# A diffusion step on eight cores: modulation by quarters, zero states left out, key decay on ScalarE

## The chip, the cores and the metric

The kernel runs on all 8 cores of one Trainium2 chip, one program on different data, with no exchange between the cores. The metric is device time in microseconds of the slowest core. Each core has TensorE (PE, matmuls; its weight loads are shown as PEld), VectorE (DVE), ScalarE (ACT), GpSimd (POOL) and SyncE (SP), which only issues loads and stores. Each engine runs its own list of instructions in order; semaphores make it wait for others.

## The reference

One layer on tokens of 1,024 features. Cores 0 to 3 each take one sample of 1,024 noisy tokens and two prompts of 256 tokens, cores 4 to 7 six prompts. A core thus has 1,536 tokens, 12 chunks of 128; chunks 0 to 7 are group 0, chunks 8 to 11 (two prompts) group 1.

```
mod = silu(c) @ w_ada + b_ada                  # nine rows of 1,024: shift, scale, gate, three times
hh = rms(x, g0) * (1 + mod1) + mod0;  x += 0.5 * mod2 * rms(swiglu(hh, w_ffn1), g1)
hh = rms(x, g2) * (1 + mod4) + mod3;  q, k, v, g, u, vs, gates = hh @ w_in
# retention, chunks of 128, forward and backward, a state S (128 x 256) for each of 4 heads
o = (q k^T * decay mask) v + (q * q_dec) S
S = S * chunk_dec + (k * k_dec)^T v
# group norm of o, times silu(g); beside it a gated MLP on u and vs; both gated and summed by w_out
x += mod5 * rms(y, g3);  then a second feed-forward like the first, with mod6 to mod8
```

Samples start from cached states, prompts from a state of zeros. Outputs are all tokens and the final states of the prompts.

## The kernel before

The order of the work is written out by hand in `order(on)`: it calls `on(name, ...)` for each step, and each of the five engine programs (`pe_prog`, `act_prog`, `dve_prog`, `pool_prog`, `sp_prog`) has a function for the steps in which it takes part. So all engines follow one list, each in order, and a step's place in the list decides what stands behind it on every engine. There is no planner and there are no costs.

Weights come in slots of 128x2048 (1 MB of f32 in memory, 0.5 MB of bf16 on chip) into a ring of 12 (`Wt`). POOL issues them all (`weights()`, L1237), in the order of their first use on TensorE; the next load of a slot waits in POOL's own list until TensorE has finished with what is in it. SP issues the loads and stores of tokens and rows. PSUM has 8 banks, given out in turn by `banks.take`, or fixed ones by `banks.give`.

The steps that the change touches:

- **Start.** SP loads token chunk 0, then the small tables and `quad`, waits for the last weight of modulation row 1 and loads chunks 1 to 3, waits for the first weight of row 0 and loads 4 to 7. TensorE spreads three rows (`RG`, `RA`, `RB`) over 128 partitions with f32 matmuls of one row, then `ada0` multiplies silu(c), repeated 128 times, by the weights of rows 1 and 0: eight slots, eight matmuls of 256 columns each. VectorE makes gain `RA` and shift `RB` of them. `sq` squares a chunk on ScalarE (L804) and raises the sum to -0.5 on POOL (L1245, L1248); `pre` applies gain (L1013) and shift (L1019) to a whole chunk; `T` transposes it on TensorE (L598), and ScalarE copies it to `hT` (L813). `ada(r)` computes row r once more for both conditions, as two rows, on VectorE (L1000, L1006) and by SP through `rows_s` in memory; from there it is spread over the partitions for later use.
- **First feed-forward.** `hid(L, j, t)`: block j (128 hidden features, two matmul groups of eight, 128x512) for token tile t (four chunks). It waits for the four chunks of `hT`. ScalarE takes silu (L834), VectorE multiplies (L1052). Blocks 0 to 3 of tile 0 come first, then the rest of tiles 0 and 1, then tile 2.
- **Keys, group 0.** After the feed-forward's output (`y`, `y3`, `post`) come `K(0,7)` down to `K(0,0)`: eight matmuls for k, sixteen for v. VectorE rotates k (rope, L1059 to L1070) and multiplies it by the backward decay (L1084) into `kw`; ScalarE copies v (L840). `UB(c)`: four matmuls decayed k by v (`outer`); ScalarE casts the state before (L856), VectorE adds to it (`state`, L1093, four steps). Between them stand `sq`, `pre` and `T` of chunks 8 to 11.
- **Output, a chunk at a time.** `q` (rope in two parts, `q` and `qa`), `kq` (transposes, L672; copy, L861), `uf` (forward state), `g`, `sc` (scores, mask), `o` (three matmuls a head: scores by v, query by forward state, query by backward state), `norm`, `rg`, `rgT` (L708). POOL decays k forward in its part of `q` (L1276).
- **Output projection and keys, group 1.** `W(0,c)` for c = 0 to 7 with `post(1,c)`, `sq`, `pre` and `T` of the second feed-forward; `K(1,11)` stands after c = 2, `K(1,10)` after c = 6, `K(1,9)` and `K(1,8)`, the four `UB` and two blocks of the second feed-forward behind the loop. VectorE copies k (L1081) and decays it. Prompts 8-9 and 10-11 start from zeros: their old state is multiplied by a factor that is 0, and the matmuls and casts with it run all the same.

## Time and profile before

| what | value |
|---|---|
| median of 2 runs | 1289.79 us (1289.58 to 1290.0) |
| profiled execution, time | 1290.33 us |
| its span, core 3 (slowest; all: 1282.6 to 1288.7) | 1288.7 us |
| TensorE busy | 1213.9 us (94%) |
| VectorE, ScalarE, POOL busy | 564.1 (44%), 379.2 (29%), 222.1 (17%) |
| chain that ended last | PE 86%, DVE 4%, DMA 3%, ACT 2%, issue 2%, POOL 1% |

The chain is followed back from the last instruction to what released each step; its shares say which engine set the end. In the page's 40 slices of 32 us TensorE is at 5 tenths in the first, at 9 nearly everywhere else.

### The profile page before, as it was taken

What the parts mean: (1) busy time and instruction counts of PE and PEld (TensorE: products, weight loads), DVE (VectorE), ACT (ScalarE), POOL (GpSimd) and SP (SyncE); (2) the same over time, 40 slices, a digit from 0 to 9 for tenths busy, and PEclk for the clock granted to TensorE, in tenths of its full rate; (3) what the DMA queues carried; (4) which work ended last, traced back from release to release, by engine and by line L of the source; (5) the groups of instructions that cost most, each with busy time, mean ns of one, the idle gap of its engine ahead of it and who ended that gap; (6) DMA issues with size and microseconds to landing.
All of it is one profiled execution on the core that took longest, in us unless ns stands there. A gap on an engine that the chain in (4) does not pass through costs nothing.

```text
span 1288.7 us, 17684 instructions; the slowest of 8 cores (1282.6 to 1288.7 us)
## 1 busy us (share of the span) xinstructions
PE 1213.9 (94%) x6321; PEld 579.3 (45%) x6321; DVE 564.1 (44%) x865; ACT 379.2 (29%) x557; POOL 222.1 (17%) x395
## 2 busy tenths in 40 slices
PE   5499999999999889999999988998999999999997
PEld 2244444444444444554444434554444444444443
DVE  4445122221443786987533486466435221121232
ACT  3333111111221434883211254362123211111111
POOL 2210111110112222342000242222112010000000
PEclk8599999999999998999999999999999999999999
DMA  8991799988236945039353569779966373331332
GB/s 146 221 204 30 117 169 172 167 145 190 95 119 151 197 116 125 17 73 201 66 87 66 115 165 199 128 136 162 157 132 151 83 128 51 56 56 50 116 114 98
DMA packets 44987, 160.17 MB, mean 124 GB/s; under 512 B 5779, under 2 KB 5979, under 8 KB 44894
## 3 DMA queue, kind: packets, MB, share of 16 engines
q0 software_dynamic: 27312, 97.66, 46.0%
q1 hardware_dynamic: 15862, 55.10, 13.9%
q10 hardware_dynamic: 1728, 6.29, 1.3%
q8 instruction: 52, 0.85, 0.3%
q14 instruction: 33, 0.27, 0.1%
HBM read 231.44 MB, written 25.24 MB: 199 GB/s over the span
## 4 chain that ended last, share of the span: by engine, by line
PE 86%; DVE 4%; DMA 3%; ACT 2%; issue 2%; POOL 1%; ACTq 0%; DVEq 0%; POOLq 0%
PE ps L516 85%; DMA sb_W<-w_all 3%; PE ps L598 1%; DVE sb_t L1013 1%; DVE sb_Sb L1093 1%; DVE sb_xn L1019 1%; PE ps L672 0%; POOL sb_W L1237 0%; POOL sb_rst L1248 0%; ACT sb_Sfbf L870 0%; ACT sb_U L856 0%; PE ps L708 0%; POOL sb_rst L1245 0%; DVE sb_t L1038 0%; ACT sb_xn L878 0%
## 5 line engine op out<-in xcount | busy, mean ns | idle before, releaser
L516 PE MATMUL ps<-sb_hT,sb_W 128*128 128x512 bf16 x2688 | 596.7, 381 | 3.8 <-ACT sb_hT L813 3.8
L516 PEld LDWEIGHTS ps<-sb_hT,sb_W 128*128 128x128 bf16 x2688 | 261.7, 98 | 314.5 <-issue 10.1
L516 PE MATMUL ps<-sb_W,sb_U 128*128 128x512 bf16 (+1 forms) x1312 | 286.4, 380 | 18.2 <-DMA sb_W<-w_all 17.2
L1052 DVE TENSOR_TENSOR sb_U<-sb_tmp,ps 128x512 bf16<-128x512 f32 x132 | 90.6, 687 | 317.3 <-PE ps L516 298.9
L516 PEld LDWEIGHTS ps<-sb_W,sb_U 128*128 128x128 bf16 x1312 | 129.8, 100 | 168.6 <-issue 21.1
L1237 POOL DMA_DIRECT2D sb_W<-w_all x186 | 100.6, 550 | 594.6 <-PE ps L516 571.7
L516 PE MATMUL ps<-sb_W,sb_hT 128*128 128x512 bf16 x768 | 179.3, 390 | 14.0 <-DVE sb_Sb L1093 5.1
L834 ACT ACTIVATE sb_tmp<-ps 128x512 f32<-128x512 f32 x132 | 79.0, 598 | 328.4 <-PE ps L516 320.5
L516 PEld LDWEIGHTS ps<-sb_W,sb_hT 128*128 128x128 bf16 x768 | 75.1, 100 | 103.7 <-issue 24.8
L1038 DVE SCALAR_TENSOR_TENSOR sb_t<-ps,sb_rst,sb_RG 128x1024 f32<-128x1024 f32 x35 | 44.9, 1284 | 146.9 <-POOL sb_rst L1248 146.1
L827 ACT ACTIVATE sb_junk<-ps 128x1024 bf16<-128x1024 f32 x35 | 35.9, 1025 | 197.0 <-PE ps L516 197.0
L516 PE MATMUL ps<-sb_U,sb_W 128*128 128x512 bf16 x384 | 86.8, 379 | 0.6 <-DVE sb_W L1180 0.6
L1245 POOL TENSOR_SCALAR sb_rst<-sb_ssq 128x1 f32<-128x1 f32 x72 | 20.7, 287 | 347.6 <-ACT sb_junk L827 208.9
L913 ACT ACTIVATE sb_tmp<-ps 128x512 f32<-128x512 f32 x48 | 28.6, 598 | 126.3 <-PE ps L516 126.0
L516 PEld LDWEIGHTS ps<-sb_U,sb_W 128*128 128x128 bf16 x384 | 37.5, 98 | 46.2 <-issue 1.1
L1248 POOL TENSOR_TENSOR sb_rst<-sb_rst,sb_cols 128x1 f32<-128x1 f32 x72 | 49.4, 686 | 10.7 <-POOL sb_rst L1245 0.2
L813 ACT ACTIVATE sb_hT<-ps 128x1024 bf16<-128x1024 bf16 x36 | 36.8, 1022 | 47.9 <-PE ps L598 47.8
L1204 DVE TENSOR_TENSOR sb_tmp<-sb_tmp,ps 128x512 f32<-128x512 f32 x24 | 16.5, 687 | 67.3 <-PE ps L516 67.3
L1041 DVE TENSOR_TENSOR sb_xb<-sb_xb,sb_t 128x1024 f32<-128x1024 f32 x35 | 42.9, 1226 | 6.4 <-DVE sb_t L1038 6.4
L516 PE MATMUL ps<-sb_U 128*128 128x256 bf16 (+1 forms) x240 | 37.2, 264 | 3.4 <-ACT sb_xb L900 1.2
L598 PE MATMUL ps<-sb_identB,sb_xn 128*128 128x128 bf16 x288 | 23.6, 229 | 14.2 <-DVE sb_xn L1019 14.2
L1019 DVE TENSOR_TENSOR sb_xn<-sb_t,sb_RB 128x1024 bf16<-128x1024 f32 x28 | 34.3, 1226 | 4.3 <-DVE sb_t L1013 2.7
(141 smaller groups left out, 756.7 us busy)
## 6 DMA issues: line engine op xcount, KB each, us to landing
sb_W<-w_all POOLq DMA_DIRECT2D x186, 512.0 KB, 10.9
xs<-sb_xb SPq DMA_DIRECT2D x24, 512.0 KB, 2.9
sb_xb<-xs SPq DMA_DIRECT2D x24, 512.0 KB, 4.2
sb_U<-x_in SPq DMA_DIRECT2D x12, 512.0 KB, 20.6
sb_xb<-x_in SPq DMA_DIRECT2D x12, 512.0 KB, 5.4
y_out<-sb_xb SPq DMA_DIRECT2D x11, 512.0 KB, 2.9
sb_RG<-rows_s SPq DMA_DIRECT2D x7, 512.0 KB, 8.0
st_out<-sb_Sb ACTq DMA_DIRECT2D x6, 512.0 KB, 9.1
```

Source lines behind the costliest of these rows:

```text
L516: ins = pe.matmul(out, lhsT=lhsT, rhs=rhs, start=start, stop=stop)
L598: ins = pe.transpose(out=out[:, k * 128:(k + 1) * 128], in_=src[:, k * 128:(k + 1) * 128], identity=identB[:])
L813: a.activation(out=hT[:, :, cidx * 128:(cidx + 1) * 128], in_=src.rearrange("p (k q) -> p k q", q=128), func=AF.Copy).then_inc(*m.up("act_ ...
L827: a.activation(out=two(junk[:]), in_=pair(b), func=AF.Square, scale=1.0 / 32, accum_out=ssq[:, n:n + 1]).then_inc(*m.up("act_tile", ("post ...
L834: a.activation(out=tmp3[:, i, :], in_=ps[:, banks.at(("a_ps", L, j, t)), :], func=AF.Silu).then_inc(*m.up("act_tile", ("silu", L, j, t)))
L913: a.activation(out=tmp3[:, i, :], in_=ps[:, banks.at((f"g{nm}_ps", e, t)), :], func=AF.Sigmoid).then_inc(*m.up("act_tile", (f"sig_{nm}", e ...
L1019: v.tensor_tensor(out=xn[:, n % 2, :], in0=t1[:], in1=RB_(L, cidx)[:], op=ALU.add).then_inc(*m.up("dve_tile", ("xn", L, cidx)))
L1038: v.scalar_tensor_tensor(out=two(t1[:]), in0=pair(b), scalar=rst[:, n:n + 1], in1=two(RG[:]), op0=ALU.mult, op1=ALU.mult).then_inc(*m.up(" ...
L1041: v.tensor_tensor(out=x, in0=x, in1=t1[:], op=ALU.add).then_inc(*m.up("dve_tile", ("x", L, cidx)))
L1052: v.tensor_tensor(out=hidden[:, j, t * 512:(t + 1) * 512], in0=tmp3[:, i, :], in1=ps[:, banks.at(("b_ps", L, j, t)), :], op=ALU.mult).then ...
L1237: g.dma_start(out=Wt[i % NSLOT][:], in_=w_all[WIDX[key]]).then_inc(*m.up(f"w{i % NSLOT}", ("w", name), step=16))
L1248: g.tensor_tensor(out=col, in0=col, in1=half[:, 0:1], op=ALU.pow).then_inc(*m.up("pool_tile", done))
```

## The change

Five parts. (1) SP loads chunks 0 to 3 at once, then `quad`, and chunk 4 + i when weight i of the first feed-forward has landed. The bias row is added to the modulation by one f32 matmul of a row ahead of the eight (`mod`). Gain is applied to chunks 0 to 3 in place as soon as row 1 is there (`scale`); shift is added, and chunks transposed, by quarters of 256 features as each quarter of row 0 comes (`ada0(q)`, `Tq(q)`), and the first hidden block waits for two features blocks at a time. Five blocks of tile 0 come before tile 1. `ada(1)` stands ahead of that, `ada(0)` after the first block. (2) The backward decay of keys goes from VectorE to ScalarE, in four steps of 128 columns; in group 1 the copy of k too. (3) `post(0,11)` goes ahead of `K(0,7)`; `q(0,0)`, `q(0,1)` and `g(0,0)` go in between and behind the last keys of group 0, and POOL's forward decay is a step of its own (`kfw`). (4) Of group 1, chunks 11, 10, 9 stand in the loop of `W`, after c = 2, 4, 6, with `UB(11)` and `UB(10)`. (5) For chunks with a zero state (forward 8, 10; backward 9, 11) the cast, the decayed query and the four matmuls with it are left out, and the state after it is a copy from PSUM.

```diff
@@ -149,28 +149,34 @@
     on("setup")
     for c in range(4):
         on("sq", 0, c)
-    on("ada0")
-    on("pre", 0, 0)
+    on("ada1")
+    on("ada", 1)
     for c in range(4):
-        on("pre", 0, c + 1)
-        on("T", 0, c)
-        if c < 2:
-            on("ada", c)
-        on("sq", 0, c + 4)
-    for i, (j, t) in enumerate([(j, 0) for j in range(4)] + [(j, t) for j in range(8) for t in range(2) if j > 3 or t]):
-        if i < 3:
-            on("pre", 0, i + 5)
-        elif 11 <= i < 15:
+        on("scale", c)
+    for q in range(4):
+        on("ada0", q)
+        on("Tq", q)
+        if q == 1:
+            on("row", 1)
+    for i, (j, t) in enumerate([(j, 0) for j in range(5)] + [(j, t) for j in range(8) for t in range(2) if j > 4 or t]):
+        if 11 <= i < 15:
             on("pre", 0, i - 3)
         on("hid", 0, j, t)
+        if i == 0:
+            on("ada", 0)
+            on("row", 0)
         if i < 4:
-            on("T", 0, i + 4)
+            on("sq", 0, i + 4)
+            on("pre", 0, i + 4)
+        if 1 <= i < 5:
+            on("T", 0, i + 3)
         elif 12 <= i:
             on("T", 0, i - 4)
         if 7 <= i < 11:
             on("sq", 0, i + 1)
         if i == 11:
             on("ada", 2)
+            on("row", 2)
     for j in range(8):
         on("hid", 0, j, 2)
     for j in range(8, NJ):
@@ -178,6 +184,7 @@
             on("hid", 0, j, t)
         if j % 2 == 0 and j <= 18:
             on("ada", j // 2 - 1)
+            on("row", j // 2 - 1)
     for c in range(9):
         on("y", 0, c)
         if c >= 2:
@@ -200,8 +207,8 @@
     on("y3", 0, 3)
     on("post", 0, 10)
     on("y3", 0, 4)
+    on("post", 0, 11)
     on("K", 0, 7)
-    on("post", 0, 11)
     on("sq", 1, 9)
     on("pre", 1, 9)
     on("T", 1, 8)
@@ -218,15 +225,22 @@
     on("K", 0, 4)
     on("UB", 5)
     on("T", 1, 11)
-    for c in range(3, -1, -1):
+    for c in range(3, 0, -1):
         on("K", 0, c)
         on("UB", c + 1)
+    on("K", 0, 0)
+    on("q", 0, 0)
+    on("UB", 1)
+    on("qa", 0, 0)
     on("UB", 0)
+    on("kfw", 0, 0)
+    on("q", 0, 1)
+    on("g", 0, 0)
     for G in range(2):
         first, last = chunks(G)[0], chunks(G)[-1]
         blocks = [(e, t) for e in range(8) for t in tiles(G)]
         for i in range(first, last + 4):
-            if i <= last:
+            if i <= last and i > 1:
                 on("q", G, i)
             if first <= i - 2 <= last:
                 on("o", G, i - 2)
@@ -234,6 +248,8 @@
                 on("vs", G, first + 1)
             if i == last + 3:
                 on("u", G, *blocks[0])
+            if i <= last and i:
+                on("kfw", G, i)
             if first <= i - 1 <= last:
                 on("kq", G, i - 1)
                 on("uf", G, i - 1)
@@ -248,13 +264,13 @@
                 on("norm", G, i - 2)
             if i == last + 2 and G:
                 on("vs", G, first)
-            if first <= i - 1 <= last and G == 0:
+            if first < i - 1 <= last and G == 0:
                 on("g", G, i - 1)
             if first <= i - 1 <= last:
                 on("sc", G, i - 1)
             if first <= i - 2 <= last and G == 0:
                 on("vs", G, i - 2)
-            if i <= last:
+            if 0 < i <= last:
                 on("qa", G, i)
             if first <= i - 1 <= last and G:
                 on("g", G, i - 1)
@@ -290,23 +306,22 @@
                 on("post", 1, c)
                 if c >= 3:
                     on("T", 2, c - 3)
-                if c in (2, 6):
-                    on("K", 1, 11 if c == 2 else 10)
+                if c in (2, 4, 6):
+                    on("K", 1, 12 - c // 2)
+                    if c > 2:
+                        on("UB", 13 - c // 2)
             on("sq", 2, 6)
             on("pre", 2, 6)
             on("T", 2, 5)
+            on("K", 1, 8)
+            on("UB", 9)
             on("sq", 2, 7)
             on("pre", 2, 7)
-            on("UB", 11)
-            on("K", 1, 9)
+            on("hid", 2, 0, 0)
             on("T", 2, 6)
-            on("UB", 10)
+            on("UB", 8)
+            on("hid", 2, 1, 0)
             on("T", 2, 7)
-            on("hid", 2, 0, 0)
-            on("K", 1, 8)
-            on("UB", 9)
-            on("hid", 2, 1, 0)
-            on("UB", 8)
...
+        zero_f = lambda c_: c_ in (8, 10)
+        zero_b = lambda c_: c_ in (9, 11)
...
+            def mod(r, q, row, out, before, *names):
+
+                nm = ("ada", r, q)
+                w = W(nm)
+                for x in m.need("pe", ("ld_mod0",), ("onesf",), *before):
+                    pe.wait_ge(*x)
+                mm(out, onesf, row[0:1, q * 256:(q + 1) * 256], True, False)
+                for k in range(8):
+                    for x in m.need("pe", ("w", nm), ("cT128",)):
+                        pe.wait_ge(*x)
+                    mm(out, cT128[:, k, :], w[:, k * 256:(k + 1) * 256], False, k == 7, *(names if k == 7 else []))
...
+            def Tq(q):
+
+                for cidx in range(4):
+                    i = cidx // 2 if q == 3 else 0
+                    if cidx in (0, 2 * i):
+                        b, before = banks.take(("Tq_ps", q, i), ("hTq", q, i))
+                    out = ps[:, b, :].bitcast(BF16)
+                    for k in range(2):
+                        for w in m.need("pe", *before, ("xnq", cidx, q), ("identB",)):
+                            pe.wait_ge(*w)
+                        ins = pe.transpose(out=out[:, (4 * k + cidx) * 128:(4 * k + cidx + 1) * 128], in_=xn4(cidx)[:, (2 * q + k) * 128:(2 * q + k + 1) * 128], identity=identB[:])
+                    if cidx == (1 if q == 3 and i == 0 else 3):
+                        ins.then_inc(*m.up("pe_sum", ("Tq_ps", q, i), *([("T_ps", 0, cidx - 1), ("T_ps", 0, cidx)] if q == 3 else [])))
...
+                if (L, j, t) == (0, 0, 0):
+                    ready = lambda k: [("hTq", k // 2, i) for i in range(2 if k > 5 else 1)]
+                else:
+                    ready = lambda k: [("hT", L, 4 * t + i) for i in range(4)]
...
             def UB(cidx):
-                outer(("ub_ps", cidx), cidx, ("kbw", cidx), *banks.take2(("ub_ps", cidx), ("Sb", cidx)))
+                group = ("ub_ps", cidx)
+                outer(group, cidx, ("kbw", cidx), *(banks.take2(group, ("Sb", cidx)) if cidx > 1 else banks.give(0 if cidx else 4, 2, group, ("Sb", cidx))))
 
             def q(G, cidx):
-                b, before = banks.give(7, 1, ("q_ps", cidx), ("q_read", cidx))
+                b, before = banks.give(7 if cidx else 3, 1, ("q_ps", cidx), ("q_read", cidx))
...
+                    done = [("o_ps", cidx)] if h == 3 else []
+                    if not zero_f(cidx):
+                        for w in m.need("pe", ("qTd", cidx, 0), ("Sfbf", cidx)):
+                            pe.wait_ge(*w)
+                        mm(out, qTd[0][:, hs], Sfbf[:, ev], False, zero_b(cidx), *(done if zero_b(cidx) else []))
+                    if not zero_b(cidx):
+                        for w in m.need("pe", ("qTd", cidx, 1), ("Sbbf", cidx)):
+                            pe.wait_ge(*w)
+                        mm(out, qTd[1][:, hs], Sb_(cidx)[:, ev], False, True, *done)
...
+            def Tq(q):
+                for w in m.need("act", ("Tq_ps", q, 0)):
+                    a.wait_ge(*w)
+                src = ps[:, banks.at(("Tq_ps", q, 0)), :].bitcast(BF16).rearrange("p (k t) -> p k t", t=512)
+                n = 512 if q < 3 else 256
+                a.activation(out=hT[:, 2 * q:2 * q + 2, 0:n], in_=src[:, :, 0:n], func=AF.Copy).then_inc(*m.up("act_tile", ("hTq", q, 0), *([("hT", 0, 0), ("hT", 0, 1)] if q == 3 else [])))
+                for w in m.need("act", ("xnq", 3, q)):
+                    a.wait_ge(*w)
+                a.activation(out=RB[:, q * 256:(q + 1) * 256], in_=ps[:, banks.at(("mod_ps", 0, q)), 0:256], func=AF.Copy).then_inc(*m.up("act_tile", ("mod_read", 0, q), *([("RB", 0, 0)] if q == 3 else [])))
+
...
+                if G:
+                    for w in m.need("act", ("k_ps", cidx), ("uf_ps", 7), ("kq_ps", 7)):
+                        a.wait_ge(*w)
+                    a.activation(out=k_(cidx), in_=ps[:, banks.at(("k_ps", cidx)), :], func=AF.Copy).then_inc(*m.up("act_tile", ("k", cidx), ("k_read", cidx)))
+                for h in range(4):
+                    hs = slice(h * 128, (h + 1) * 128)
+                    for w in m.need("act", ("k", cidx), ("kd",), ("ub_ps", cidx + 2) if cidx < 6 or cidx in (8, 9) else ("uf_ps", 7) if G else ("y_ps", 0, 11)):
+                        a.wait_ge(*w)
+                    ins = a.activation(out=kw[cidx % 2][:, hs], in_=k_(cidx)[:, hs], func=AF.Copy, scale=kd[:, 4 + h:5 + h])
...
+                if zero_b(cidx):
+                    return
...
+            def scale(cidx):
+
+                for w in m.need("dve", ("pre_rstd", 0, cidx), ("RA", 0, 0)):
+                    v.wait_ge(*w)
+                v.scalar_tensor_tensor(out=xst[:, cidx, :], in0=xst[:, cidx, :], scalar=rst[:, cidx:cidx + 1], in1=RA[:], op0=ALU.mult, op1=ALU.mult).then_inc(*m.up("dve_tile", ("xs", cidx)))
+
+            def ada0(q):
+                qs = slice(q * 256, (q + 1) * 256)
+                shift = ps[:, banks.at(("mod_ps", 0, q)), 0:256]
+                for cidx in range(4):
+                    for w in m.need("dve", ("mod_ps", 0, q), ("xs", cidx)):
                         v.wait_ge(*w)
-                    v.tensor_tensor(out=RA[:, hs], in0=RA[:, hs], in1=t1[:, hs], op=ALU.add).then_inc(*m.up("dve_tile", ("RA", 0, 0)))
-                for half in range(2):
-                    hs = slice(half * 512, (half + 1) * 512)
-                    for w in m.need("dve", ("mod_ps", 0, half), ("RB0",)):
-                        v.wait_ge(*w)
-                    v.tensor_tensor(out=RB[:, hs], in0=RB[:, hs], in1=ps[:, banks.at(("mod_ps", 0)) + half, :], op=ALU.add).then_inc(*m.up("dve_tile", *([("RB", 0, 0), ("mod_read", 0)] if half else [])))
-                t1_by[0] = ("RA", 0, 0)
-
-            def ada(r):
+                    v.tensor_tensor(out=xn4(cidx)[:, qs], in0=xst[:, cidx, qs], in1=shift, op=ALU.add).then_inc(*m.up("dve_tile", ("xnq", cidx, q)))
+                t1_by[0] = ("Tq_ps", 3, 1)
...
             def state(psn, cidx, n, ct, d, prev, cast, done, *frees):
                 b = banks.at((psn, cidx))
+                if zero_b(cidx) if d else zero_f(cidx):
+                    for w in m.need("dve", (psn, cidx), prev, *frees):
+                        v.wait_ge(*w)
+                    v.tensor_copy(out=two(S_out(n)), in_=pair(b)).then_inc(*m.up("dve_tile", done))
+                    return
...
-                load_xst(0)
+                for i in range(4):
+                    load_xst(i)
                 for w in m.need("sp", ("quad0",)):
                     s.wait_ge(*w)
                 for q in range(4):
                     s.dma_start(out=quad[32 * q:32 * q + 2].rearrange("p r e -> p (r e)"), in_=quad_d[q]).then_inc(*m.up("ld_quad", ("ld_quad",), step=16))
-                for w in m.need("sp", ("w", ("ada", 1, 3))):
-                    s.wait_ge(*w)
-                for i in range(1, 4):
-                    load_xst(i)
-                for w in m.need("sp", ("w", ("ada", 0, 0))):
-                    s.wait_ge(*w)
-                for i in range(4, 8):
-                    load_xst(i)
+                for i in range(4):
+                    for w in m.need("sp", ("w", ("w1", 0, i))):
+                        s.wait_ge(*w)
+                    load_xst(4 + i)
...
+            def rows(r):
                 if r == 1:
+                    return
+                for i in (1, 0) if r == 0 else (r,):
+                    for w in m.need("sp", ("adar", i)):
+                        s.wait_ge(*w)
+                    for q in range(4):
+                        s.dma_start(out=rows_s[i, :, q * 256:(q + 1) * 256], in_=SS[1][32 * q:32 * q + 2, (i % 4) * 256:(i % 4) * 256 + 256]).then_inc(*m.up(f"st_row{i}", ("st_row", i), step=16))
+                if r == 0:
```

## Rows read from the trace of the kernel before

**Rows 1.** Windows by stage: us, busy PE, PEld, DVE, ACT, POOL, PEclk, DMA share, GB/s.

```profile
47.60:65.00 17.40, 9.12 (x104) 5.98 (x104) 13.82 (x14) 8.26 (x12) 7.91 (x14) 0.60 0.99 215
...
430.00:479.00 49.00, 44.84 (x236) 21.73 (x235) 41.15 (x72) 21.30 (x25) 6.12 (x13) 0.97 0.61 150
479.00:505.00 26.00, 20.92 (x110) 10.43 (x108) 16.98 (x43) 8.72 (x9) 7.79 (x10) 0.80 0.81 160
...
765.00:801.00 36.00, 27.97 (x147) 13.79 (x145) 24.44 (x35) 18.04 (x22) 11.90 (x19) 0.91 0.94 179
```

**Rows 2.** Timeline of the start: start, us, engine, line, operation [idle before <-releaser].

```profile
28.96 1.06 ACT L804 ACTIVATE sb_junk<-sb_U 128x1024 bf16<-128x1024 f32 x1 [1.01 <-DMA sb_U<-x_in]
...
37.77 1.06 ACT L804 ACTIVATE sb_junk<-sb_U 128x1024 bf16<-128x1024 f32 x1 [7.66 <-DMA sb_U<-x_in]
...
47.49 1.06 ACT L804 ACTIVATE sb_junk<-sb_U 128x1024 bf16<-128x1024 f32 x1 [3.72 <-DMA sb_U<-x_in]
...
47.64 1.87 PE L516 MATMUL ps<-sb_W,sb_U 128*128 128x256 bf16 x8 [3.44 <-DMA sb_W<-w_all]
...
50.40 1.28 DVE L1013 SCALAR_TENSOR_TENSOR sb_t<-sb_U,sb_rst,sb_RA 128x1024 f32<-128x1024 f32 x1
...
56.28 0.42 DVE L1000 SCALAR_TENSOR_TENSOR sb_Sb<-ps,sb_xb 128x256 f32<-128x256 f32 x1 [0.55 <-PE ps L516]
...
65.04 5.75 PE L516 MATMUL ps<-sb_hT,sb_W 128*128 128x512 bf16 x16 [1.26 <-ACT sb_hT L813]
```

**Rows 3.** Chain of waits, 70 to 120 us: start, us, what.

```profile
75.14 3.45 PE ps L516 x16
...
84.20 32.33 PE ps L516 x176
```

**Rows 4.** ScalarE's timeline: two set-up exps, and a group norm's four steps.

```profile
25.51 0.39 ACT L796 ACTIVATE sb_U<-sb_U 128x128 f32<-128x128 f32 x1
...
25.80 0.39 ACT L797 ACTIVATE sb_U<-sb_U 128x128 f32<-128x128 f32 x1
...
516.16 1.94 ACT L878 ACTIVATE sb_xn<-ps,sb_rn 128x256 f32<-128x256 f32 x4 [1.15 <-DVE sb_Sb L1093]
```

**Rows 5.** Timeline of the first group's first key chunks.

```profile
431.06 0.69 DVE L1059 TENSOR_TENSOR sb_t<-ps,sb_tmp 128x512 f32<-128x512 f32 x1
...
436.80 5.30 PE L516 MATMUL ps<-sb_W,sb_hT 128*128 128x512 bf16 x16 [2.58 <-DVE sb_t L1038]
...
443.12 1.14 ACT L856 ACTIVATE sb_U<-sb_xb,sb_cc 128x1024 bf16<-128x1024 f32 x1
...
446.50 1.28 DVE L1013 SCALAR_TENSOR_TENSOR sb_t<-sb_xb,sb_rst,sb_Sb 128x1024 f32<-128x1024 f32 x1 [0.48 <-POOL sb_rst L1248]
...
449.21 0.69 DVE L1059 TENSOR_TENSOR sb_t<-ps,sb_tmp 128x512 f32<-128x512 f32 x1
...
456.36 0.69 DVE L1059 TENSOR_TENSOR sb_t<-ps,sb_tmp 128x512 f32<-128x512 f32 x1
```

**Rows 6.** Timeline of the last key chunk and the first output chunk.

```profile
475.68 1.66 DVE L1093 SCALAR_TENSOR_TENSOR sb_Sa<-sb_Sa,sb_cc,ps 128x256 f32<-128x256 f32 x4 [1.10 <-PE ps L516]
...
477.25 0.68 DVE L1059 TENSOR_TENSOR sb_t<-ps,sb_tmp 128x512 f32<-128x512 f32 x1
...
479.51 0.69 DVE L1084 TENSOR_TENSOR sb_U<-sb_U,sb_kd 128x512 bf16<-128x512 bf16 x1
...
483.28 3.57 PE L516 MATMUL ps<-sb_W,sb_hT 128*128 128x512 bf16 x8 [2.23 <-DVE sb_Sb L1093]
...
498.47 0.27 PE L516 MATMUL ps<-sb_U 128*128 128x256 bf16 x1
```

**Rows 7.** Timeline, PE, end of the second group's keys.

```profile
774.03 1.01 PE L598 MATMUL ps<-sb_identB,sb_xn 128*128 128x128 bf16 x8 [4.49 <-DVE sb_xn L1019]
...
801.52 1.89 PE L516 MATMUL ps<-sb_W,sb_hT 128*128 128x512 bf16 x8 [2.92 <-DVE sb_Sb L1093]
```

**Rows 8.** Timeline, PE, in the second group's output of one chunk.

```profile
823.06 0.38 PE L516 MATMUL ps<-sb_U 128*128 128x256 bf16 x2
```

115 lines of the change are left out of this document (52 added, 63 removed).

## The prediction

> **What bounds the kernel now.** I read the page first: the chain that ended last is nearly all TensorE's, so a change pays only where TensorE waits or runs at its low clock. The windows by stage then show where that is: up to 84 us, 430 to 505 us, 733 to 801 us and a little in 801 to 858 us. In 47.6 to 65 us it is busy 9.1 of 17.4 us, in 479 to 505 us 20.9 of 26 at a clock of 0.80, in 765 to 801 us 28.0 of 36 at 0.91 [rows 1]; from 130 to 430 us it never stops. Last the timeline of each of these stretches, for who ends each wait. Times below are of the profiled execution, 1290.33 us for a span of 1288.7 us, 0.5 us above the median of the two runs (1289.79).
>
> **A. The start.** Before: the last of the eight modulation weights (ada 0, 3) lands at 47.6, sums, gain, shift and transposes follow in a row, and the first hidden block starts at 65.04 [rows 2]. At 84.2 the first block of the second token tile starts, with four blocks of the first done [rows 3]. The loads set the pace: DMA is full (0.99 [rows 1]), and a token chunk and a weight that travel together take some 4.8 us the pair (chunk 1 is squared as it lands at 37.77, chunk 3 at 47.49 [rows 2]).
> By the notes: the Trainium skill, DMA: Bandwidth & Descriptors (Queues, rings and completion order) has an engine turn by turn through its queues, a packet each; by it more loads on SP's queue slow POOL's weights, and the trace agrees, with this pace.
> After: chunks 1 to 3 follow chunk 0 (squared at 28.96) without SP's wait: 33.8, 38.6 and 43.4. The eighth weight keeps its place in a full queue, less the load of chunk 4, now held behind it: 46.5. VectorE: chunk 3 is scaled from 43.4 plus 2.9 (47.49 to 50.40, square and rstd) for 1.3, to 47.6; then 16 adds of 256 columns with one row step among them. The nearest row for an add is the 0.42 us step on 256 PSUM columns [rows 2]; started back to back I take 0.36, so 5.8, plus 0.9: 54.3. That is later than the last modulation sum (46.5 plus 1.9 for eight matmuls), so VectorE, not the weight, sets the first block: 54.3. From there five blocks at 3.45 [rows 3], 2.3 for the first at low clock (5.75 against 3.45), the second modulation group 1.9, four transposes 1.8 and the last copy 1.3: 78.9; waits of the transposes on VectorE, which squeezes gain and shift (2.7) between the products, 1.1: 80.0. Chunk 7's load, now gated on w1's fourth weight, would land at 71 (50, 2 of latency, four at 4.7) and its transpose be ready at 78; it just fits. Before, the same work (five blocks) was done at 84.2 + 3.45 = 87.65. A gives 7.6. Bounds: 3 (the gated chunks come 5 us later) to 11 (adds at half of 0.36). The second silu, moved behind the exps, brings a table load ahead of the first square, but chunk 3 lands later: nothing. The two f32 row broadcasts dropped lay beside loads: nothing; the bias matmuls that replace them run before their weight lands: nothing. SP stands in its set-up until w1's fourth weight (64), past the row stores, which go out at 56.8 today; chunks 8 to 11 and the two rows then follow chunk 7 at 4.7 each, so to some 100 us (my estimate), and the third tile's gain needs them at 101: nothing, and no cover left.
>
> **B. First group's keys on ScalarE.** Before, VectorE decays a chunk in one step, at 479.51, 2.26 us after the rope began at 477.25 [rows 6]. After, ScalarE does it in four steps of 128 columns. The trace has no such product; the nearest are its exps on 128 columns with a scale per partition, 0.39 us each, 0.29 from start to start: 1.26 in all. Lower bound 0.7 (VectorE's own step), upper 1.9 (four group-norm steps of 256 columns) [rows 4, 6]. The gain looks like 0.69 of VectorE per chunk. But ScalarE runs in order, and behind the decay it has the cast of the state, then the square of the next chunk, whose rstd VectorE needs; and the decay waits for VectorE's rope. So the engines now take turns: rope 2.3, decay 1.2, cast, square and rstd 3.4 (443.12 to 446.50), gain and shift 2.7 (to 449.21): 9.6 a pass, where today's is 7.2 (449.21 to 456.36) [rows 5].
> By the notes: the Trainium skill, ScalarE: Activation LUTs (Rules for kernel authors) sends a multiply to VectorE and gives 0.3 us plus 0.83 ns an element per activation; four would be an estimated 1.6 us, and seven passes 2.6 us longer than I take. The trace agrees on the direction (0.69 there against 1.26 here).
> Pass by pass: post(11) moved ahead takes away the wait of 2.58 us and the low-clock matmuls at 436.80, but puts the rope of chunk 7 from 431.1 to 433.8 [rows 5]. Then square of chunk 9 at 437.3, rope of 6 at 442.3, of 5 at 451.9, of 4 at 461.4, today 456.36: 5.0 late, with TensorE waiting 4.1 and 3.2 for transposes 9 and 11 and slow afterwards. From chunk 4 to 0 there is no square: rope 2.3, decay 1.2, cast 1.3, state 1.57 (475.68 to 477.25 [rows 6]) make 6.4, against 5.6 of TensorE's work (24 matmuls at 0.216 and one outer product): rope of 0 at 487, today 477.25. Here the other half pays: today TensorE idles 5.1 in 479 to 505 us [rows 1] and runs sixteen matmuls at 446 ns for 216 [rows 6], 8.8 in all; q(0), q(1) and g(0) now fill these. Following the chain (decay of 0 done 490.4, UB(0), q(1), g(0) to 496.2, transposes, copy, cast, state, mask), o(0) starts at 501.9, today 498.47 [rows 6]. B costs 3.4. Bounds: a gain of 15 (all those waits and low clocks vanish) to a loss of 14.
>
> **C. Second group's keys in the output loop.** The loop of W(0..7) is VectorE's: four steps like that at 50.40 [rows 2] a chunk, 5.4 with gaps, against TensorE's 4.1; a key chunk's cast and decay, 0.7 each, leave it. ScalarE gets 0.6 + 1.26 after the copy of v, again ahead of a square, so gain and shift of the chunk behind come 1.6 later each time. Three key chunks (5.2 each) instead of two stand in the loop, so W(7) ends at 773.7, not 769.1. After it the wait of 4.49 us on transpose 5 [rows 7] stays: POOL waits for W(7) before it issues four weights, and only then makes the rstd. Then K(8), UB(9), a hidden block, T(6), UB(8), a hidden block, T(7), without today's waits of 1.14 and 2.92: 796 to 797.7, today q(8) starts at 801.52 [rows 7]. C gives 4.5; bounds 0 and 10 (8.0 idle in 765 to 801 [rows 1], less the 4.49, plus 2.9 at 801.52, low clock 2.8, and 1 before 765).
>
> **D. Zero states left out.** Four chunks save four matmuls each at 0.11 (two take 0.38, one 0.27) [rows 8]: 1.8. Casts, decayed queries and a faster state (copy for four fused steps) lie beside; the waits on the hidden product at g (0.7 to 1.2) come from TensorE's own second sum just before: 0.2. D gives 2.0, bounds 1 to 3.
>
> **Sum.** 1290.3 - 7.6 + 3.4 - 4.5 - 2.0 = 1279.6; 0.5 less for the median: **1279**.
>
> **Rivals.**
> 1. *Relief.* VectorE was what held both key stretches (41 of 49 us busy in 430 to 479 [rows 1]), ScalarE idles more than half, so the turns don't bind: B gives 12 and C 8. 1290.3 - 7.6 - 12 - 8 - 2 = 1261. For it: every wait in 479 to 505 ends at VectorE. Against: the order of ScalarE's steps. Chance 0.17.
> 2. *The loads take the start.* Chunks 4 to 7 each wait for a w1 weight and then for their own 4.8, so the second tile starts at 85: A gives 2.6, the rest as forecast: 1284. For it: DMA at 0.99 [rows 1]. Chance 0.13.
> 3. *Slower: ScalarE's turn costs more.* Steps as in the group norm make the decay 1.94 [rows 4]: seven passes 4.9 longer, two more low-clock spells of 2.8 in B (B costs 14), and in C four chunks lose 0.7 each and the gain goes (C 0). 1290.3 - 7.6 + 14 - 2 = 1294.7, 1294 by the median. It decides once B and C together cost over 9.6. For it: ScalarE waits on VectorE and the reverse. Chance 0.12.
> 4. *The zero states are no work today* (casts and sums of zeros hidden entirely, matmuls filling waits): D nothing, 1281; inside the forecast. Chance 0.03.
>
> **Chances.** Forecast 0.55 (own range 1271 to 1287), the rest as above. A measurement here tells 2% from no change, so the marks are 1264 and 1315.6. Below 1264 lies most of rival 1: 0.13. Above 1315.6 almost nothing: 0.01. Between: 0.86. The range 1265 to 1291 takes in the forecast, rival 2 and half of each end.
>
> **What would show it.** A: first 128x512 block at 54 (51 to 58) and the second tile from 80; a wait for w_all or x_in there speaks for rival 2. B: the four ScalarE steps at 0.29 from start to start and VectorE idle before gain and shift by 2 us or more, with transposes of chunks 9 and 11 waiting 3 to 4 us; ropes 9.6 apart, later 6.4. If ropes stay 7 apart, rival 1. No wait between the keys of chunk 0 and kq(0) over 2.5 us. C: the wait of 4.5 after W(7) still there, none at q(8). D: o of chunks 8 to 11 with eight matmuls. Wrong would be, above all, a stretch from 430 us to o(0) that is shorter than today's 68 us.

## The result: eight tenths of a per cent slower

The changed kernel takes 1300.35 us (median of 9 runs, 1297.90 to 1331.32) against 1290.15 us for the kernel before (median of 8 runs, 1288.02 to 1290.73). The ratio of the two is 1.0078, with a 95% interval of 1.0067 to 1.0089: slower, where 1279 us was forecast, and outside the range of 1265 to 1291. Executions in which the cores of one die show a lower clock and take longer, such as the one of 1331.32 us, are left out of every ratio here. The profiled execution of the changed kernel took 1300.52 us, its slowest core spans 1299.0 us.

The page of the changed kernel, its first lines (busy us, share of the span, instructions; then the busy tenths of 40 slices, and the granted clock):

```profile
span 1299.0 us, 17683 instructions; the slowest of 8 cores (1287.8 to 1299.0 us)
...
PE 1220.6 (94%) x6313; PEld 579.6 (45%) x6313; DVE 547.8 (42%) x843; ACT 390.2 (30%) x608; POOL 216.8 (17%) x393
...
PE   6589999999999888999999997998999999999997
...
PEclk9999999999999899999999999998999999999998
```

The shares hardly differ from before, so the loss has to be looked for by stage. I read it as the distance between the same point of the two traces (slowest core of each), in time from the start of the span. The cores of one kernel differ by up to 11 us (1287.8 to 1299.0), and the slowest is core 3 before and core 5 after, so the distances say where, and the runs below say how much. The mean over all eight cores of each kernel, which I give beside them, has the same course: +4.9 us at the first point, +8.1 at the end.

"Behind o(11)" is the start of the long run of matmuls that follows the output of the last chunk, so the point has all sixteen zero-state matmuls of before ahead of it:

| point | before | after | distance | that is, this step | forecast for it |
|---|---|---|---|---|---|
| first tile's five blocks done and second tile starts | 87.65 | 91.88 | +4.2 | A: +4.2 | -7.6 |
| first output chunk behind us, long run of matmuls | 504.84 | 515.19 | +10.3 | B: +6.1 | +3.4 |
| first long block of u, end of that loop | 586.35 | 599.67 | +13.3 | nobody's: +3.0 | 0 |
| q(8) | 801.52 | 812.69 | +11.2 | C: -2.1 | -4.5 |
| behind o(11) | 858.13 | 866.85 | +8.7 | D: -2.5 | -2.0 |
| end | 1288.7 | 1299.0 | +10.3 | rest: +1.6 | 0 |

Now the rows behind the first two and the third. The timeline of the start of the changed kernel (start, us, engine, line, operation, idle time before and what ended it), which answers to [rows 2]:

```profile
43.30 1.06 ACT L865 ACTIVATE sb_junk<-sb_U 128x1024 bf16<-128x1024 f32 x1 [3.29 <-DMA sb_U<-x_in]
...
46.84 0.74 DVE L1068 TENSOR_TENSOR sb_xn<-sb_U,ps 128x256 bf16<-128x256 f32 x2
...
47.41 0.70 PE L617 MATMUL ps<-sb_identB,sb_xn 128*128 128x128 bf16 x4 [12.92 <-DVE sb_xn L1068]
...
48.70 1.22 PE L539 MATMUL ps<-sb_RB,sb_U 1*128 1x256 f32 x2
...
49.85 1.89 PE L539 MATMUL ps<-sb_W,sb_U 128*128 128x256 bf16 x8
...
51.84 0.75 DVE L1068 TENSOR_TENSOR sb_xn<-sb_U,ps 128x256 bf16<-128x256 f32 x2 [3.59 <-PE ps L539]
...
52.41 0.70 PE L617 MATMUL ps<-sb_identB,sb_xn 128*128 128x128 bf16 x4 [0.68 <-DVE sb_xn L1068]
...
63.58 5.18 PE L539 MATMUL ps<-sb_hT,sb_W 128*128 128x512 bf16 x16
```

The fourth token chunk is squared at 43.30, as forecast (43.4), and VectorE makes its first two adds at 46.84. But then it waits 3.59 us for TensorE: the modulation matmuls of the second quarter stand, in TensorE's order, behind the transposes of the first, and those have just waited 12.92 us for VectorE. So each quarter goes round once, 47.41, 52.41 and so on by 5.0: bias 1.22, modulation 1.89, adds, transposes. The first block comes at 63.58, where 54.3 was forecast. (On the eight cores it comes between 57.0 and 64.3, before between 59.4 and 65.0: the loads land at different times, and a few microseconds between two cores need not come from the kernel.)

The timeline of a pass in the first group's keys, and of the last one, which answer to [rows 5] and [rows 6]:

```profile
446.62 0.69 DVE L1146 TENSOR_TENSOR sb_t<-ps,sb_tmp 128x512 f32<-128x512 f32 x1
446.66 1.01 PE L642 MATMUL ps<-sb_identB,sb_xn 128*128 128x128 bf16 x8 [4.32 <-DVE sb_xn L1106]
...
448.87 1.28 ACT L910 ACTIVATE sb_U<-sb_U,sb_kd 128x128 bf16<-128x128 bf16 x4 [4.42 <-DVE sb_U L1157]
450.05 1.13 ACT L929 ACTIVATE sb_U<-sb_xb,sb_cc 128x1024 bf16<-128x1024 f32 x1
...
451.29 1.66 DVE L1178 SCALAR_TENSOR_TENSOR sb_xb<-sb_xb,sb_cc,ps 128x256 f32<-128x256 f32 x4 [2.51 <-ACT sb_U L929]
...
456.21 0.69 DVE L1146 TENSOR_TENSOR sb_t<-ps,sb_tmp 128x512 f32<-128x512 f32 x1
...
493.47 0.34 ACTq L919 DMA_DIRECT2D st_out<-sb_Sa  x1
...
504.57 1.66 DVE L1178 SCALAR_TENSOR_TENSOR sb_Sa<-sb_xb,sb_cc,ps 128x256 f32<-128x256 f32 x4 [2.86 <-DMA st_out<-sb_Sa]
...
507.31 0.37 PE L539 MATMUL ps<-sb_U 128*128 128x256 bf16 x1 [2.45 <-DVE sb_U L1238]
```

From rope to rope it is 9.59 us (446.62 to 456.21), the forecast's 9.6, and VectorE idles 2.51 behind ScalarE's cast. What was not forecast stands at the end: the store of a state, which ScalarE issues behind the first step of its decay at 493.47, holds its buffer until 504.4, and the forward state that writes there starts at 504.57. TensorE waits 2.45 us for what follows on it before the first output (507.31), and its first matmuls take 0.37 us where [rows 6] has 0.27 for the same: the granted clock from 507.0 to 510.5 is 0.51, the lower of its two levels (1.2 GHz of 2.4). This core alone has the wait for the store. The other seven need 82.1 to 82.2 us from the first rope to the copy of the transposed keys of chunk 2, this one 84.3.

The timeline of TensorE at the end of the first group's output loop and at q(8):

```profile
595.86 3.52 PE L539 MATMUL ps<-sb_hT,sb_W 128*128 128x512 bf16 x8 [2.21 <-ACT sb_xb L975]
...
793.68 0.96 PE L642 MATMUL ps<-sb_identB,sb_xn 128*128 128x128 bf16 x8 [4.56 <-DVE sb_xn L1106]
...
812.69 1.89 PE L539 MATMUL ps<-sb_W,sb_hT 128*128 128x512 bf16 x8 [2.26 <-DVE sb_U L1139]
```

595.86 is the first block of u. In the kernel before it begins without a wait and its eight matmuls take 1.89 us; here it waits 2.21 us for ScalarE's gelu of vs and then runs at half speed, at a granted clock of 0.51 (595.8 to 599.3). Nothing in the diff is about u. All eight cores have this wait (2.21 to 2.37 us), but six of them go on at full speed behind it; core 6, for one:

```profile
587.25 1.89 PE L539 MATMUL ps<-sb_hT,sb_W 128*128 128x512 bf16 x8 [2.21 <-ACT sb_xb L975]
```

On those six the stretch from chunk 2's keys to the long block of u is 1.3 to 1.5 us longer than before (75.7 to 75.8 us against 74.3), on core 5 it is 3.0. The stretch in which the second group's keys lie keeps its wait of 4.56 us, as forecast ([rows 7]: 4.49), and q(8) waits 2.26 us where none was forecast.

The end of the second group's output loop, the kernel before and the changed one, and a block behind it in the changed one:

```profile
858.13 7.07 PE L516 MATMUL ps<-sb_W,sb_hT 128*128 128x512 bf16 x32
...
866.85 7.07 PE L539 MATMUL ps<-sb_W,sb_hT 128*128 128x512 bf16 x32
...
894.15 2.89 PE L539 MATMUL ps<-sb_hT,sb_W 128*128 128x512 bf16 x8
```

Of the 2.5 us that the loop gives, 1.6 are lost again behind it: this block takes 2.89 us for 1.89 before (885.27), and a wait at 908.00 is 0.98 for 0.63.

### The profile page after: what moved, and what is told of

Read it like the earlier page. It is cut to its first block, busy times and chain, and to the rows that moved or that the text cites. A ratio compares the mean times of both kernels' runs of the same rounds, so it can differ in the third digit from the quotient of the medians.

```text
span 1299.0 us, 17683 instructions; the slowest of 8 cores (1287.8 to 1299.0 us)
## 1 busy us (share of the span) xinstructions
PE 1220.6 (94%) x6313; PEld 579.6 (45%) x6313; DVE 547.8 (42%) x843; ACT 390.2 (30%) x608; POOL 216.8 (17%) x393
## 4 chain that ended last, share of the span: by engine, by line
PE 83%; DVE 5%; DMA 4%; ACT 3%; issue 2%; POOL 1%; SPq 1%; DVEq 0%; ACTq 0%; POOLq 0%
PE ps L539 81%; DMA sb_U<-x_in 3%; PE ps L642 1%; DMA st_out<-sb_Sa 1%; DVE sb_t L1100 1%; ACT sb_U L910 1%; DVE sb_xn L1106 1%; DVE sb_t L1125 1%; POOL sb_rst L1335 1%; ACT sb_U L929 0%; ACT sb_junk L865 0%; DVE sb_Sa L1178 0%; PE ps L617 0%; POOL sb_rst L1332 0%; DVE sb_xb L1128 0%
## 5 line engine op out<-in xcount | busy, mean ns | idle before, releaser
L539 PEld LDWEIGHTS ps<-sb_U,sb_W 128*128 128x128 bf16 x384 | 37.5, 98 | 46.5 <-issue 1.4
L1335 POOL TENSOR_TENSOR sb_rst<-sb_rst,sb_cols 128x1 f32<-128x1 f32 x72 | 46.8, 650 | 10.7 <-POOL sb_rst L1332 0.4
L874 ACT ACTIVATE sb_hT<-ps 128x1024 bf16<-128x1024 bf16 x32 | 32.6, 1018 | 41.0 <-PE ps L642 40.9
L1100 DVE SCALAR_TENSOR_TENSOR sb_t<-sb_xb,sb_rst,sb_RA 128x1024 f32<-128x1024 f32 x20 | 26.3, 1316 | 24.9 <-POOL sb_rst L1335 23.8
L642 PE MATMUL ps<-sb_identB,sb_xn 128*128 128x128 bf16 x256 | 20.4, 225 | 17.0 <-DVE sb_xn L1106 16.9
```

The lines of the kernel that those rows point to most:

```text
L539: ins = pe.matmul(out, lhsT=lhsT, rhs=rhs, start=start, stop=stop)
L642: ins = pe.transpose(out=out[:, k * 128:(k + 1) * 128], in_=src[:, k * 128:(k + 1) * 128], identity=identB[:])
L874: a.activation(out=hT[:, :, cidx * 128:(cidx + 1) * 128], in_=src.rearrange("p (k q) -> p k q", q=128), func=AF.Copy).then_inc(*m.up("act_ ...
L1100: v.scalar_tensor_tensor(out=t1[:], in0=x, scalar=rst[:, n:n + 1], in1=RA_(L, cidx)[:], op0=ALU.mult, op1=ALU.mult).then_inc(*m.up("dve_ti ...
L1335: g.tensor_tensor(out=col, in0=col, in1=half[:, 0:1], op=ALU.pow).then_inc(*m.up("pool_tile", done))
```

## The experiments

Two theories stood against each other in each place. **Start**: TensorE's order (each quarter's modulation behind the transposes of the quarter before) or the loads. **Keys**: the order on ScalarE (cast and square behind a decay that waits for the rope), or the length of the decay and what was moved around it. **u**: the handing out of PSUM banks, or something else that TensorE waits for there. All runs below are compared with runs of the kernel before on the same chip; the changed kernel's own ratio is 1.0078 (1.0067 to 1.0089).

**1. The start of before in the changed kernel.** All of the diff but what is in the order ahead of the first hidden blocks, the modulation, and the loads of the start.

```
-    for q in range(4):
-        on("ada0", q)
-        on("Tq", q)
+    on("ada0")
+    on("pre", 0, 0)
...
```

> The changed kernel with the start of before (modulation by halves, its loads, its order up to the second token tile). If the new start costs what the offsets between the two traces say (4.2 us at the first long run of TensorE), the time is 1300.3 - 4.2 = 1296 and the first block of the second tile starts at 84 again. If a late start is made up for later (the loads of chunks 8 to 11 and the rows come no later), the time stays within 1 us of 1300.

Ratio 1.0053 (1.0035 to 1.0070): 0.0025 below the changed kernel, 3.2 us. In its trace the second tile starts at 85.75 with four blocks done, which is 89.2 with the fifth: 2.7 earlier than in the changed kernel (by the mean over the cores 3.9), and the end is 2.9 earlier. The new start costs, and it isn't made up for later. The 3.2 are not the start alone, though: with the start of before u gets bank 6 (see run 5), its first block has no wait at 590.12, and a wait of 1.26 us stands behind it.

**2. The decay back on VectorE, everything else as changed.**

```
-                    ins = a.activation(out=kw[cidx % 2][:, hs], in_=k_(cidx)[:, hs], func=AF.Copy, scale=kd[:, 4 + h:5 + h])
...
+                v.tensor_tensor(out=kw[cidx % 2].rearrange("p (h d) -> p h d", d=128), in0=k_(cidx).rearrange("p (h d) -> p h d", d=128), in1=kd[:, 4:8].unsqueeze(2).to_broadcast([128, 4, 128]), op=ALU.mult)
```

> The changed kernel with the decay of the keys (and the cast of the second group's) back on VectorE, everything else as changed. If VectorE and ScalarE taking turns makes the passes long, the ropes stand 7 to 8 us apart instead of 9.6, the store of a state is issued about a microsecond after it is ready, and the time is 1300.3 - 11 = 1289 (9.1 of the first group's loss and 2 of the rest). If the loss comes from what else was moved in that stretch (queries and gate in between the last keys, the post step ahead), it stays at 1298 or above.

Ratio 0.9966 (0.9954 to 0.9978): 14.4 us faster than the changed kernel, more than expected, and faster than the kernel before. VectorE's timeline:

```profile
441.06 0.69 DVE L1136 TENSOR_TENSOR sb_t<-ps,sb_tmp 128x512 f32<-128x512 f32 x1
...
443.32 0.69 DVE L1161 TENSOR_TENSOR sb_U<-sb_U,sb_kd 128x512 bf16<-128x512 bf16 x1
443.93 1.65 DVE L1175 SCALAR_TENSOR_TENSOR sb_xb<-sb_xb,sb_cc,ps 128x256 f32<-128x256 f32 x4
445.50 1.28 DVE L1090 SCALAR_TENSOR_TENSOR sb_t<-sb_xb,sb_rst,sb_Sb 128x1024 f32<-128x1024 f32 x1
...
448.21 0.69 DVE L1136 TENSOR_TENSOR sb_t<-ps,sb_tmp 128x512 f32<-128x512 f32 x1
```

The pass is 7.15 us, as before, and VectorE stands in it without a gap: state and gain follow at once on the decay, since cast and rstd were made while it turned the keys. From the first rope to the keys of chunk 2 it is 71.6 us (435.48 to 507.06), in the kernel before 81.0 (2.7 of them for the step post(11), which has gone ahead of the first rope since), in the changed one 84.3. So what else was moved in this stretch gains, and the loss comes with the decay's move alone.

**3. All four quarters of the modulation ahead of the transposes.**

```
     for q in range(4):
         on("ada0", q)
+    for q in range(4):
         on("Tq", q)
```

> The changed kernel with one order changed: on TensorE all four quarters of the shift's modulation run ahead of the transposes, instead of each quarter's modulation standing behind the transposes of the quarter before. If that order is what made the start late, the sixteen adds run back to back from 46 us, the first 128x512 block starts at 54 instead of 63.6, the second tile follows some 8 us earlier and the time is 1300.3 - 8 = 1292. If the loads set it (rival), the first block is no earlier than 61 and the time 1298 or above.

Ratio 1.0001 (0.9989 to 1.0012), 10 us faster than the changed kernel. The timeline of TensorE:

```profile
45.84 1.86 PE L540 MATMUL ps<-sb_W,sb_U 128*128 128x256 bf16 x8 [1.96 <-DMA sb_W<-w_all]
...
54.14 5.04 PE L540 MATMUL ps<-sb_hT,sb_W 128*128 128x512 bf16 x16
...
66.70 0.61 PE L643 MATMUL ps<-sb_identB,sb_xn 128*128 128x128 bf16 x8 [2.97 <-DVE sb_xn L1107]
...
82.31 24.33 PE L540 MATMUL ps<-sb_hT,sb_W 128*128 128x512 bf16 x112 [1.26 <-ACT sb_hT L875]
```

The first block stands at 54.14: the forecast's 54.3, with one line of the order changed. On the eight cores it stands between 49.2 and 55.1. So the loads allowed it all along, and the order was the cause. The second tile starts at 82.31, 9.6 earlier than in the changed kernel (91.88), and that is what the whole kernel gains. A wait of 2.97 us for chunk 4 stays, the reason that it isn't 80.0.

**4. The decay on ScalarE, but behind cast and square** (first group; the second group's decay stays where it was). `dec` is the loop of four steps, taken out of ScalarE's `K`.

```
     on("K", 0, 6)
     on("UB", 7)
     on("sq", 1, 10)
+    on("dec", 0, 6)
     on("pre", 1, 10)
...
         on("K", 0, c)
         on("UB", c + 1)
+        on("dec", 0, c)
```

> The changed kernel with the first group's decay still on ScalarE, but behind the cast of the state and behind the square of the next chunk instead of ahead of them. If what costs is that cast and square stand behind a decay that waits for VectorE's rope, the ropes come 7 us apart or less, VectorE's wait ahead of gain and shift (2.5 us) goes, the store no longer ends a wait, and the time is 1300.3 - 10 = 1290. If it is the length of ScalarE's decay itself (1.28 us for four steps against 0.69), at most 3 us come back: 1297 or above.

Ratio 0.9957 (0.9940 to 0.9974): 15.6 us less than the changed kernel by the ratios. The same four steps of ScalarE, with the same length, in another place:

```profile
442.85 0.69 DVE L1156 TENSOR_TENSOR sb_t<-ps,sb_tmp 128x512 f32<-128x512 f32 x1
...
443.12 1.14 ACT L939 ACTIVATE sb_U<-sb_xb,sb_cc 128x1024 bf16<-128x1024 f32 x1
...
444.16 1.05 ACT L871 ACTIVATE sb_junk<-sb_xb 128x1024 bf16<-128x1024 f32 x1
...
444.93 1.65 DVE L1188 SCALAR_TENSOR_TENSOR sb_xb<-sb_xb,sb_cc,ps 128x256 f32<-128x256 f32 x4
...
445.20 1.27 ACT L920 ACTIVATE sb_U<-sb_U,sb_kd 128x128 bf16<-128x128 bf16 x4
...
449.28 0.69 DVE L1156 TENSOR_TENSOR sb_t<-ps,sb_tmp 128x512 f32<-128x512 f32 x1
```

Cast and square lie under the rope, the state starts without a wait at 444.93, the decay (1.27 us) lies under the state, and the pass is 6.43 us (the next 6.58). From the first rope to the copy of the transposed keys of chunk 2 it is 69.7 us (437.88 to 507.56), in the changed kernel 84.3 (438.07 to 522.38), before 81.0 (431.06 to 512.03). The length of the decay costs nothing; its place in the queue cost 14.6 us on the slowest cores. On the seven cores of the changed kernel that don't wait for the store it cost 12.4 (82.1 against 69.7); the other 2.2 are the store and the low clock behind it. The Trainium skill, PSUM — Partial Sum Buffer (Engine vs sequencer instructions), calls the queues of ScalarE, VectorE and GpSimd strict FIFO; by that rule whatever stands behind a waiting step waits with it, and these two traces agree, 2.51 us a pass.

The wait of a state for `st_out`, too, is in the slowest core's trace of every kernel here that has the first group's decay ahead of the cast (2.58 to 2.89 us: the changed kernel and runs 1, 3, 5, 6 and 7), and in no other.

**5. Another bank for u.** In the program banks are handed out in turn, and whoever takes one waits for its last reader. The change takes other numbers of banks at the start (quarters instead of halves) and two fewer at each of UB(1) and UB(0), and so shifts everything that comes behind: u(0) stood in bank 2 before, now in bank 4, one of the two of vs.

```
             def u(G, e, t):
+                if (G, e, t) == (0, 0, 0):
+                    banks.i += 6
```

> The changed kernel with one number changed: the ring from which PSUM banks are handed out in turn is moved on by six ahead of the first block of u of the first group, so that this block stands in bank 2, as in the kernel before, and not in bank 4, which the second sum of vs still holds until ScalarE's gelu has read it. If the extra 3.0 us between the last gate of the output loop and the steady run are this shift of the ring, the wait of 2.2 us and the eight slow matmuls behind it go and the time is 1300.3 - 3 = 1297. If TensorE would have waited there for something else (the copy of rg's product, the next gelu), less than 1 us comes back: 1299.5 or above.

TensorE's timeline:

```profile
591.34 1.89 PE L539 MATMUL ps<-sb_hT,sb_W 128*128 128x512 bf16 x8
...
821.42 2.75 PE L539 MATMUL ps<-sb_W,sb_hT 128*128 128x512 bf16 x12 [0.89 <-DVE sb_U L1141]
826.98 4.25 PE L539 MATMUL ps<-sb_W,sb_hT 128*128 128x512 bf16 x12 [2.81 <-DMA sb_W<-w_all]
```

and its windows there (us, busy PE, PEld, DVE, ACT, POOL, granted clock, DMA share, GB/s):

```profile
800.00:820.00 20.00, 19.41 (x111) 9.63 (x109) 9.90 (x13) 8.20 (x11) 6.16 (x8) 1.00 0.93 183
820.00:840.00 20.00, 15.36 (x82) 7.46 (x81) 8.44 (x21) 5.61 (x8) 1.25 (x2) 0.91 1.04 180
```

In its place the theory holds: u starts without a wait, at full speed, and from the keys of chunk 2 to the long block of u it is 74.3 us (520.23 to 594.53), as before (74.3), against 77.3 in the changed kernel. q(8), which always stands in bank 7, has no wait either: the second half of the hidden block ahead of it was in bank 7 in the changed kernel, and is in bank 5 here and before, so its 2.26 us were the same shift. With it the stretch from the long block of u to q(8) is 210.9 us (594.53 to 805.45), against 213.0 in the changed kernel and 215.2 before. But the kernel gains little: ratio 1.0070 (1.0040 to 1.0101), which can't be told from 1.0078. The last row of the timeline says where it goes: counted from the keys of chunk 2, TensorE comes 5.1 us earlier to the second group's output loop, and there it waits 2.81 us for a weight and then runs slow. DMA is full there (1.04); in the changed kernel the weight lands before TensorE asks for it. Of the eight cores only the slowest has this wait (one more has 0.33), and the slowest sets the time.

**6. Zero states computed again.**

```
-        zero_f = lambda c_: c_ in (8, 10)
...
-                if zero_b(cidx):
-                    return
```

> The changed kernel with the zero states computed again (casts, decayed queries, products and sums of the four chunks as before). By the forecast's term the time is 2.0 us longer (1302.3); by the offsets between the two traces 1.0 us (1301.3); if the zero states lie beside other work altogether, 1300.3. Bounds of the forecast: 1 to 3 us.

Ratio 1.0114 (1.0098 to 1.0130): 4.6 us slower than the changed kernel, above the forecast's bound of 3. In the traces 2.5 us lie in the output loop itself (from the copy of chunk 8's transposed queries and keys to behind o(11), 45.5 against 43.1): 1.8 for the sixteen matmuls, the rest for longer waits for the hidden product. Another 3.2 lie ahead of that copy, in two rows, and 1.6 come back behind the loop, where the kernel that leaves the zero states out runs slow:

```profile
806.42 3.61 PE L535 MATMUL ps<-sb_hT,sb_W 128*128 128x512 bf16 x16 [1.32 <-DVE sb_Sb L1162]
...
812.91 3.46 PE L535 MATMUL ps<-sb_W,sb_hT 128*128 128x512 bf16 x8 [2.26 <-DVE sb_U L1128]
```

The first wait, for a state, isn't there in the changed kernel, whose state steps of these chunks are one copy; and the eight matmuls of q(8) take 3.46 us for 1.89. With ScalarE behind VectorE, the casts and state steps that the forecast took for hidden were not.

**7. The order of before in the loop of W.**

```
-                if c in (2, 4, 6):
-                    on("K", 1, 12 - c // 2)
...
+                if c in (2, 6):
+                    on("K", 1, 11 if c == 2 else 10)
```

> The changed kernel with the order of before in the first group's output loop (two key chunks inside the loop, two behind it), the decay still on ScalarE. By the forecast's term the spread of the chunks was worth 4.5 us: 1304.8. By the offsets between the traces 2.1 us: 1302.4. If it is worth nothing once the decay stands on ScalarE, 1300.

Ratio 1.0087 (1.0073 to 1.0102). By the ratios 1.2 us, by the traces 1.5 (from the long block of u to q(8), 214.5 against 213.0), and the intervals overlap: here the order that was to give 4.5 gives about one, or nothing. But this run does not isolate the order. It shifts the banks too: q(8) waits 0.68 in it for 2.26 in the changed kernel. With that 1.6 added, the order would be worth some 3 (my estimate).

**8. Three mends together**: those of runs 3, 4 and 5.

> The changed kernel with the three mends together: all four quarters of the shift's modulation ahead of the transposes, the first group's decay on ScalarE behind the cast and the square, and the ring of banks moved on by six ahead of u. If the three causes are separate they add: 1300.3 - 9.6 - 14.6 - 3.0 = 1273, with the second tile at 82, the state kernels' passes 6.5 us apart and no wait ahead of u. If an earlier start or an earlier key stretch only runs into a later wait (loads of weights in the first group's output loop), no more than 20 us come back: 1280.

1273.2 us, ratio 0.9880 (0.9864 to 0.9896): 1.2% faster than the kernel before. By the ratios it is 25.5 us faster than the changed one, by the medians 27.1; the sum of the three was 27.2. Within the intervals the causes add, as separate ones do. In the traces the bank's 3.0 us hold here (from chunk 2's keys to the long block of u 74.3), and q(8) has no wait; a wait of 1.83 us for a weight in the second group's output loop is new.

**9. The mends of 3 and 5, the decay on VectorE.**

> The kernel with the start and the ring mended, as in the run with all three mends, but with the decay of both groups' keys (and the cast of the second group's) on VectorE instead of on ScalarE behind cast and square. It asks whether ScalarE is any better a place for the decay once its order is right. If only the order of ScalarE was at fault and the placement is worth nothing, the time equals that of the three mends within 1.5 us: 1273. If ScalarE, ordered right, relieves VectorE, this is slower by one decay (0.69 us) for each of the seven passes of the first group: 1278. If ScalarE costs anyway, it is faster: 1270.

A single execution counts here (1272.3 us), so there is no interval: it says only that the placement is worth no more than a few microseconds. In its trace, from the first rope to chunk 2's keys it is 71.5 us (426.39 to 497.89), with the decay late on ScalarE 69.7 (426.58 to 496.25): 1.8 us for ScalarE, of which nothing is left at the end.

**10. Two rstds ahead of GpSimd's weight loads**, on top of run 8.

```
+        if i < 4:
+            on("sq", 0, i + 4)
         if i == 0:
             on("ada", 0)
...
             for c in range(8):
+                if c == 7:
+                    on("sq", 2, 5)
                 on("W", 0, c)
```

> The three mends and two steps more moved ahead of TensorE work that GpSimd waits for before it issues weights: the square and rstd of chunk 4 ahead of the first modulation group at the start, and the square and rstd of chunk 5 of the third pass ahead of the last output product W(7). If GpSimd, standing in its wait for a free weight slot, is what makes these rstds late, the wait ahead of transpose 4 falls from 3.0 to 1 or 2 us, the wait of 4.6 us ahead of transpose 5 falls to 1 or less, and the time is 1273.2 - 5 = 1268. If the weights of the second group's output loop set the pace behind it (DMA is full from 800 us), the second gain is given back there as a longer wait for w_all and the time is 1272.

1279.0 us, ratio 0.9911 (0.9892 to 0.9931): slower than run 8, against both expectations. TensorE's timeline:

```profile
64.73 0.61 PE L654 MATMUL ps<-sb_identB,sb_xn 128*128 128x128 bf16 x8 [0.46 <-DVE sb_xn L1124]
69.84 0.61 PE L654 MATMUL ps<-sb_identB,sb_xn 128*128 128x128 bf16 x8 [1.06 <-DVE sb_xn L1124]
75.72 0.61 PE L654 MATMUL ps<-sb_identB,sb_xn 128*128 128x128 bf16 x8 [1.81 <-DVE sb_xn L1124]
80.84 0.61 PE L654 MATMUL ps<-sb_identB,sb_xn 128*128 128x128 bf16 x8 [1.06 <-DVE sb_xn L1124]
...
767.88 0.61 PE L654 MATMUL ps<-sb_identB,sb_xn 128*128 128x128 bf16 x8 [3.96 <-DVE sb_xn L1124]
...
807.88 5.28 PE L551 MATMUL ps<-sb_W,sb_hT 128*128 128x512 bf16 x12 [4.38 <-DMA sb_W<-w_all]
```

GpSimd, which stands at a weight load without a free slot before it makes the rstd, was one cause of the wait of 2.97. But behind it stand the loads of chunks 4 to 7, for which ScalarE's squares now wait: TensorE's wait goes to 0.46 and comes back as 1.06, 1.81 and 1.06 (4.4 in all). On five of the eight cores the first wait is 3.4 to 3.6 us even so. The wait of 4.56 falls only to 3.96, since ScalarE now comes to that square behind its decay and cast of the keys, at 762.7. And the weights of the second group's output, issued later, are waited for 4.38 instead of 1.83. Each cure took away a wait that wasn't the only one in its place. Part of the distance to run 8 is none of this: the first block itself stands 1.9 us later in this trace (53.54 for 51.67). That lies within what the cores of one run differ by (47.1 to 54.0 here, 48.0 to 53.1 in run 8).

**11. Queries and gate back in the output loop**, on top of run 8.

```
-    on("q", 0, 1)
-    on("g", 0, 0)
...
-            if i <= last and i > 1:
+            if i <= last:
                 on("q", G, i)
```

> The three mends, but the first group's q(0), q(1) and g(0) back in the output loop (GpSimd's decays for the forward state too), as in the kernel before. The ring is moved on by two, so that u stands in bank 2 again. If the fill takes up TensorE's waits between the last keys and the first output (5.1 us idle and 8.8 us of low clock in the kernel before), undoing it costs 5 to 10 us: 1278 to 1283. If the waits there are gone anyway once the decay stands behind the cast, it costs under 2 us: 1275.

1278.8 us, ratio 0.9907 (0.9883 to 0.9931). From the first rope to chunk 2's keys it is 74.6 us (429.55 to 504.12) instead of 69.7: filling TensorE's waits with q(0), q(1) and g(0) is worth 4.9 us in its place and 3.5 by the ratios.

## Why the prediction was wrong

**A failed at one step above all.** "Started back to back" for the sixteen adds on VectorE is the sentence that failed. The adds do take what was put down for them (two in 0.74 us), chunk 3 is squared at 43.30 (43.4), the last modulation starts at 45.84 in run 3 (46.5), and that run puts the first block at 54.14. But the prediction took the modulation of each quarter for work that is done when its weight lands, and never wrote down TensorE's own order, in which it stands behind transposes that wait for VectorE. By the same order a second term was wrong: the bias matmuls were put at nothing, as they "run before their weight lands", and here they stand in the round of 5.0 us with 1.15 each. The first block is 9.3 us late by this (63.58 for 54.3). The other 2.6 lie between the first block and the second tile, 28.3 us for 25.7: 1.1 was put down for waits of the transposes there, and that of chunk 4 alone is 2.97, in run 3 too. +4.2 measured, -7.6 forecast: 11.8 of the 21 us by which the sum was off.

**B was right in mechanism and low in size.** Passes of 9.6, later 6.2 to 6.6 (forecast 6.4), VectorE idle for 2.5, transposes waiting 4.3 and 3.4 (forecast 4.1 and 3.2); the rope of chunk 0 comes at 491.13, which is the forecast's 487 plus A's 4.2. o(0) comes at 507.31, 1.2 later than forecast. Of this 0.7 is the store, a term that was missing (69.2 us from the first rope to o(0), on the seven cores without that wait 68.5 to 68.6); the other 0.5 the chain's own. The low clock behind it, 1.5, was missing too. So +6.1 for +3.4. The page of the Trainium skill that the prediction weighed, ScalarE: Activation LUTs (Rules for kernel authors), put the decay at an estimated 1.6 us; the rows have 1.28, the prediction's 1.26. But run 4 shows that neither number mattered: with the same 1.27 us in another place of the queue B gives 8.5 instead of costing 6.1: from the second tile to chunk 2's keys run 4 takes 415.9 us (91.69 to 507.56), the kernel before 424.4, the changed one 430.5.

**Nobody's 3.0.** The prediction spoke of matmuls that moved, and of queues, but not of the banks that are handed out in turn. Every step added or taken anywhere shifts all that follow. Here it put u into a bank that gelu still reads. What that costs was 3.0 on the slowest core and 1.8 by the mean of all, as the clock fell on two of them only.

**C was right but for the banks.** The waits that it named behave as said (4.56 stays), but q(8), for which none was forecast, waits 2.26 us for the hidden product, by the same shift of the banks. Where that is mended (run 5), the stretch from the long block of u to q(8) is 4.2 us shorter than before, by the mean of the cores 4.5 (to the copy of chunk 8's transposed queries and keys): the forecast's 4.5. In the changed kernel it is 2.1.

**D was right where it counted, and left a place out.** -2.5 by the distance of the traces for the forecast's -2.0: 1.8 for the matmuls, as in the sum, and some 0.7 for shorter waits, for which it had 0.2. But with ScalarE in turn with VectorE leaving the zero states out is worth 4.6 (run 6). The 3.2 us ahead of the loop, for casts and state steps that were to "lie beside", had not been counted, nor the 1.6 that the loop's gain loses again behind it.

Of the rivals the third, slower because ScalarE's turn costs more, gave 1294; it was the right sign, by a longer decay, which isn't what happened. No rival had a late start by order; the one on the start (loads) would still have gained 2.6.

The sum of the errors: A 11.8, B 2.7, banks 3.0, C 2.4, D -0.5, rest 1.6: 21.0, the way from a span 10.7 us shorter than before to one 10.3 longer.

## What to carry to other kernels

When a step goes to another engine, write down the queue of that engine from step to step and ask what stands behind the new one while it waits; the place is worth more than the length (12.4 us on a core without the wait for the store, where the length differs by 0.6 us a chunk). Do the same for TensorE: work whose inputs are long there must stand ahead of work that waits. And where buffers are handed out in turn, look at which buffer each later step gets before and after the change.

## What the hardware showed that was not expected

The same wait does not always cost the same. Ahead of u, behind the same steps, all eight cores of the changed kernel wait 2.21 to 2.37 us, and the eight 128x512 matmuls behind it take 1.89 us on six of them, 2.61 on core 4 and 3.52 on core 5 (595.86). At q(8) in run 6 they take from 1.89 to 3.46 us behind the same wait of 2.26, in the changed kernel 1.89 on every core. So a wait costs its own length or nearly twice that; what decides between the two no run here shows. A store of one state, 512 KB, took 10.9 us from its issue to landing at 493.47 while weights came in, where a pass is 6.4: a buffer used two states later is then not free.
